# A decoder trunk on one core: the second mixer's two input projections as seven block products each

## The chip, the core and the metric

The kernel runs on one core of a Trainium2 chip. The metric is the device time of one execution in microseconds, 2145.35 in the median of three runs. TensorE (PE in the rows) multiplies, VectorE (DVE) and GpSimd (POOL) do elementwise work, ScalarE (ACT) does copies, scalings and functions, and SyncE (SP) issues nearly all DMAs. SBUF is the on-chip memory, PSUM the accumulators of TensorE, in eight banks of 128 x 512 float32.

## The reference, cut to what matters

Two layers work on x of 1024 positions by 1024 features. Each has a mixer and a gated convolutional feed-forward block. The change concerns the second layer's mixer:

```python
def mixer_c(h, w_in_c, g_sgu, w_spatial, b_spatial, w_out_c):
    B, S, _ = h.shape
    z = jax.nn.gelu(h @ w_in_c)
    u, v = jnp.split(z, 2, axis=-1)
    v = rms_norm(v, g_sgu).reshape(B, S // SGU_CHUNK, SGU_CHUNK, N_GROUPS_C, GROUP_C)
    ws = w_spatial * jnp.tril(jnp.ones((SGU_CHUNK, SGU_CHUNK), dtype=w_spatial.dtype))
    sv = jnp.einsum('gts,bnsgc->bntgc', ws, v) + b_spatial.T[:, :, None]
    return (u * sv.reshape(B, S, D_SGU)) @ w_out_c
```

h is x after an RMS norm with a gain per feature. All arithmetic is float32.

## The kernel before

Every matrix product is computed in three matmuls. Each operand is split into a high part, rounded to the matmul's format, and a low part, the rest; high x high, high x low and low x high are added in PSUM. So each operand needs a copy that rounds (on ScalarE or GpSimd) and a subtraction (on VectorE or GpSimd) before TensorE can use it.

Work is written out by hand, engine by engine, in one order for each engine, with semaphores between them. An engine takes its instructions strictly in that order.

The feed-forward blocks use a 2x2 block scheme with seven products already; the stage around the change begins with the last steps (`D3`, eleven of them) of the first block's down projection. VectorE makes the low part of each step's operand (`d_lo`, L1910) and adds finished results to x (L1921). Between these it does, for each of the eight tiles of x and half of the positions, the low part of the mixer's operand (`act_lo`, L1930) and the running sum of squares (`acc`, L1975).

Then the mixer. `v_tile` computes v as 16 tiles of 128 positions by 512 features, each 8 x 3 matmuls, the gain and not yet the norm applied to x. The norm's factor per position (`rstd`) is found meanwhile and enters with the GELU on ScalarE (L2447), which is followed by a square that sums (L2450) for the second norm. `c_u` computes u as eight tiles of 128 features by 1024 positions, each 16 x 3 matmuls; two of them come before the spatial products, so that TensorE has work while v is normed (L2003), and six after. The 64 spatial products write to four slots of two banks in turn (L1368), and VectorE takes each slot with bias and gain (L2022). u is scaled by `rstd` (L2009), goes through GELU (L2458), gates v (L2014), and is split into `act_hi` and `act_lo` for the output projection (`WOC`).

The weights of v, u and the output projection arrive in 128 x 1024 tiles in `w_raw`. GpSimd makes high and low parts (L594, L597), a tile at a time, each released by a finished piece of TensorE's work. The scale, the operands `act_hi` and `act_lo`, and the weights' slots are made once for all tiles that read them.

Of the kernel before, what the change touches and what calls it, by code (L numbers as in the profile page):

```python
# [29 lines left out]
P = 128  # L30
# [63 lines left out]
def build(nc, xT, pos, consts, logmul, gains, wgu, bgu, wgl, w_in, w_out, w_u, w_v, w_outc, wsT, bsp,  # L94
          w_up, w_dn, conv, outT):
    with ExitStack() as ctx:
# [49 lines left out]
        cz = sb("cz", 184, [P, 2, S])  # L146
# [86 lines left out]
        s_eps = sem("eps_written")  # L233
# [73 lines left out]
        def raw_count(n, i):  # L307
            return sum(16 if kind == 3 else 32 for m, (kind, _) in enumerate(USES[:n]) if m % 8 == i)

        PER_FFN = {  # L310
# [4 lines left out]
            "dfb": tuple(32 * len(range(i, NBLK, 4)) for i in range(4)), "dsum": len(SUMS), "dhi": STEPS + NBLK, "dlo": STEPS + NBLK, "dk": STEPS, "dres": 0,  # L315
# [78 lines left out]
        class Csem:  # L394
            def __init__(self):
                self.slot = sem("c_v_weight_slot_used")
                self.vf = sem("c_v_gelu")
                self.vsq = sem("c_v_squares")
                self.rn = sem("c_rstd_rows")
                self.rnf = sem("c_rstd_rows_taken")  # L400
                self.t = sem("c_tiny_steps")
                self.ta = sem("c_tiny_act")
                self.vn = sem("c_v_normed")
                self.ws = sem("c_spatial_masked")
                self.ready = sem("c_result_ready")
# [31 lines left out]
        V_BANKS = (4, 5, 6, 0, 1, 2)  # L437
        WO_SLOT = (0, 1, 2, 3, 0, 1, 0, 1)
        SLOT = (3, 2, 0, 1)
        CU_SLOT = (3, 2)  # L440
        WOC_SLOT = (0, 1)
# [5 lines left out]
        R_V = R_F0  # L447
        R_CU = R_V + 2 * ST
        R_WOC = R_CU + KT
# [6 lines left out]
        def _(sp):  # L456
# [108 lines left out]
            for t in range(8):  # L565
                if t < 2:
                    sp.wait_ge(*past(f0.dlo, split_count(D3 * NBLK + 1)))
                plain(N_V + t, w_v[t])
                if t == 3:
                    sp.wait_ge(*past(f0.dk, STEPS))  # L570
                    sp.dma_start(bspb[:], bsp.partition_broadcast(P)).then_inc(s_cmx, 16)
                    sp.dma_start(wst[:], wsT).then_inc(s_cmx, 16)
            for m in range(KT):
                plain(N_CU + m, w_u[m])
            for m in range(KT):
                plain(N_WOC + m, w_outc[m])
# [11 lines left out]
        def _(pool):  # L588
# [86 lines left out]
            for t in range(4):  # L675
                plain(N_V + t, SLOT[t], past(f0.dlo, split_count(D3 * NBLK + (6, 7, 9, 8)[t])))
            for t in range(4):
                plain(N_V + 4 + t, SLOT[t], (C.slot, t + 1) if t < 3 else (s_proj, R_V + ST))
            for m in range(KT):
                plain(N_CU + m, CU_SLOT[m % 2], (C.slot, 4 + m) if m < 2 else (s_proj, R_CU + m - 1))  # L680
            plain(N_WOC, WOC_SLOT[0], (C.slot, 6))
            plain(N_WOC + 1, WOC_SLOT[1], (s_proj, R_CU))
            with pool.Fori(0, (KT - 2) // 2) as i:
                for t in range(2):
                    looped(N_WOC + 2 + t, i, 2, WOC_SLOT[t], (s_proj, i * 2 + (R_WOC + t + 1)))
# [116 lines left out]
        def _(pe):  # L802
# [366 lines left out]
            def residual(O, base, first):  # L1169
                for m in range(first, KT):  # L1170
                    if m >= 4:
                        pe.wait_ge(O.added, m - 3)
                    elif O is WOC:
                        pe.wait_ge(C.free, 13 + m)
                    project(slot2(m), WO_SLOT[m] if O is WO else WOC_SLOT[m % 2], base + m + 1, O.lo if m == 0 else None,
                            O.used if m == KT - 1 else None)
# [122 lines left out]
            def v_tile(half, st, ks=range(KT)):  # L1299

                n = 8 * half + st
                bank = V_BANKS[n % 6]
                if n < 6 and ks[0] == 0:
                    pe.wait_ge(*past(f0.xadd, (16, 16, 16, 17, 17, 18)[n]))
                if n == 4:
                    pe.wait_ge(CN.lo, 2 * KT)
                if n >= 6 and ks[0] == 0:
                    pe.wait_ge(C.vf, n - 5)
                out = ps[:, bank, :]
                for k in ks:  # L1310
                    i, kk = k // 2, k % 2
                    slot = SLOT[i]
                    if st == 0:
                        pe.wait_ge(s_wsplit, N_V + 4 * half + i + 1)
                    if n == 0:
                        pe.wait_ge(CN.lo, k + 1)
                    cols = slice(kk * HALF, (kk + 1) * HALF)
                    pcols = slice(st * P, (st + 1) * P)
                    pe.matmul(out, act_hi[:, k, pcols], w_hi[:, slot, cols], start=(k == 0), stop=False)
                    pe.matmul(out, act_hi[:, k, pcols], w_lo[:, slot, cols], start=False, stop=False)  # L1320
                    ins = pe.matmul(out, act_lo[:, k, pcols], w_hi[:, slot, cols], start=False, stop=(k == KT - 1))
                    if k == KT - 1:
                        ins.then_inc(s_proj, 1)
                    elif st == ST - 1 and kk == 1:
                        ins.then_inc(C.slot, 1)
# [5 lines left out]
            for h in range(2):  # L1331
                pe.wait_ge(*past(f0.hacc[h], KT - 1))
            for h in range(2):
                ins = pe.matmul(ps[:, 3 + 4 * h, :], ones[:], acc[:, LAST[h]], start=True, stop=True)
            ins.then_inc(norms[2].sum.sem, 1)
            v_tile(0, 3)
            v_tile(0, 4)
            pe.wait_ge(*past(norms[2].rstd, 1))
            for st in range(ST):
                ins = pe.matmul(ps[:, 7, st:st + 1], rstd[0:1, st * P:(st + 1) * P], ones[0:1, 0:1], start=True, stop=True)  # L1340
            ins.then_inc(C.rn, 1)

            for k in range(0, KT, 2):
                for st in range(5, ST):
                    v_tile(0, st, (k, k + 1))
            for k in range(0, KT, 2):
                for st in range(3):
                    v_tile(1, st, (k, k + 1))
            for st in range(3, ST):
                v_tile(1, st)  # L1350

            def c_u(r, m):
                if r >= 4:
                    pe.wait_ge(C.free, r - 3)
# [23 lines left out]
        def _(dve):  # L1378
# [426 lines left out]
            def ffn(F, layer, norm, nxt, last):  # L1805
# [153 lines left out]
                if last:  # L1959
                    return  # L1960
# [599 lines left out]
```

## Time and profile before

| | |
|---|---|
| runs shown | 2144.52, 2145.35, 2147.61 us |
| profiled execution, its own time | 2148.89 us |
| its span from first to last instruction | 2147.1 us |
| TensorE busy | 2103.5 us, 98% of the span |
| VectorE busy | 1486.9 us, 69% |
| ScalarE busy | 877.8 us, 41% |
| GpSimd busy | 882.1 us, 41% |

Times in the rows are microseconds from the span's start unless a column is a mean in ns. A busy share is an average over stages with different limits; for a change in one stage, that stage's rows count. A row's length is that of an instruction with its waiting inside the engine; matmuls overlap, so the distance between starts tells their cost.

### The profile page before, as it was taken

What the parts mean: (1) busy time and instruction counts of PE and PEld (TensorE: products, weight loads), DVE (VectorE), ACT (ScalarE), POOL (GpSimd) and SP (SyncE); (2) the same over time, 40 slices, a digit from 0 to 9 for tenths busy, and PEclk for the clock granted to TensorE, in tenths of its full rate; (3) what the DMA queues carried; (4) which work ended last, traced back from release to release, by engine and by line L of the source; (5) the groups of instructions that cost most, each with busy time, mean ns of one, the idle gap of its engine ahead of it and who ended that gap; (6) DMA issues with size and microseconds to landing.
All of it is one profiled execution on the core that took longest, in us unless ns stands there. A gap on an engine that the chain in (4) does not pass through costs nothing.

```text
span 2147.1 us, 26169 instructions
## 1 busy us (share of the span) xinstructions
PE 2103.5 (98%) x10190; PEld 1710.9 (80%) x10190; DVE 1486.9 (69%) x1663; ACT 877.8 (41%) x1122; POOL 882.1 (41%) x459
## 2 busy tenths in 40 slices
PE   8999899999999999999999999999999999999997
PEld 5878677767788888888888888888788888888886
DVE  6659865573796767767798803337967767686987
ACT  4231234352554444445344431025544444444444
POOL 4323211122387776772000333433776777730000
PEclk9999999999999999999999999999999999999999
DMA  4111000003322222214986111113222222239872
GB/s 167 40 30 40 30 21 21 21 21 118 118 82 86 89 89 85 82 70 159 389 297 252 59 40 40 43 46 128 79 88 79 81 76 89 89 107 378 311 282 79
DMA packets 95100, 236.10 MB, mean 110 GB/s; under 512 B 10082, under 2 KB 12419, under 8 KB 94979
## 3 DMA queue, kind: packets, MB, share of 16 engines
q1 hardware_dynamic: 93106, 229.70, 30.0%
q10 hardware_dynamic: 1872, 4.74, 0.6%
q8 instruction: 81, 1.33, 0.3%
q14 instruction: 41, 0.33, 0.0%
HBM read 198.75 MB, written 35.65 MB: 109 GB/s over the span
## 4 chain that ended last, share of the span: by engine, by line
PE 85%; DVE 9%; ACT 2%; issue 2%; DMA 2%; SPq 0%; DVEq 0%; ACTq 0%
PE ps L1214 12%; PE ps L1216 11%; PE ps L1215 11%; PE ps L1248 6%; PE ps L1250 6%; PE ps L1251 6%; PE ps L809 5%; PE ps L812 5%; PE ps L815 5%; PE ps L1019 2%; PE ps L1021 2%; PE ps L1020 2%; DMA d_ring<-g_kept 2%; PE ps L1100 1%; PE ps L1120 1%
## 5 line engine op out<-in xcount | busy, mean ns | idle before, releaser
L594 POOL TENSOR_TENSOR w_hi<-w_raw,ones 128x1024 fp32r<-128x1024 f32 x56 | 112.6, 2011 | 776.4 <-PE ps L815 235.6
L1214 PE MATMUL ps<-t_hi,w_hi 128*128 128x512 f32 x672 | 263.9, 393 | 1.9 <-ACT snap L2323 1.5
L1216 PE MATMUL ps<-t_hi,w_lo 128*128 128x512 f32 x672 | 261.7, 389 | 0.0
L1215 PE MATMUL ps<-t_lo,w_hi 128*128 128x512 f32 x672 | 261.6, 389 | 0.0
L1248 PE MATMUL ps<-d_hi 128*128 128x512 f32 (+1 forms) x640 | 244.7, 382 | 0.9 <-DVE d_lo L1910 0.7
L1251 PE MATMUL ps<-d_hi,d_lo 128*128 128x512 f32 (+1 forms) x640 | 243.9, 381 | 0.0
L1250 PE MATMUL ps<-d_lo,d_hi 128*128 128x512 f32 (+1 forms) x640 | 243.9, 381 | 0.0
L640 POOL TENSOR_TENSOR w_lo<-w_sum,w_hi 128x1024 fp32r<-128x1024 f32 x84 | 232.7, 2780 | 23.9 <-ACT w_hi L2326 23.9
L640 POOL TENSOR_TENSOR w_lo<-w_raw,w_hi 128x1024 fp32r<-128x1024 f32 x84 | 158.4, 1885 | 175.3 <-ACT w_hi L2326 157.5
L1214 PE MATMUL ps<-act_hi,w_hi 128*128 128x512 f32 x504 | 196.2, 389 | 0.7 <-POOL w_lo L640 0.7
L1215 PE MATMUL ps<-act_lo,w_hi 128*128 128x512 f32 x504 | 196.1, 389 | 0.0
L1216 PE MATMUL ps<-act_hi,w_lo 128*128 128x512 f32 x504 | 196.1, 389 | 0.0
L809 PE MATMUL ps<-act_hi,w_hi 128*128 128x512 f32 x592 | 185.2, 394 | 2.7 <-DVE act_lo L1408 1.3
L812 PE MATMUL ps<-act_lo,w_hi 128*128 128x512 f32 x592 | 182.5, 389 | 0.0
L815 PE MATMUL ps<-act_hi,w_lo 128*128 128x512 f32 x592 | 182.3, 389 | 0.0
L1214 PEld LDWEIGHTS ps<-t_hi,w_hi 128*128 128x128 f32 x672 | 126.1, 188 | 36.1 <-ACT snap L2323 10.3
L597 POOL TENSOR_TENSOR w_lo<-w_raw,w_hi 128x1024 fp32r<-128x1024 f32 x56 | 149.7, 2673 | 4.4
L2326 ACT ACTIVATE w_hi<-w_sum 128x1024 fp32r<-128x1024 f32 x84 | 89.1, 1061 | 151.5 <-PE ps L1216 111.0
L2310 ACT ACTIVATE ps<-fz,cw 128x1024 f32<-128x1024 f32 x88 | 105.6, 1202 | 108.1 <-DVE fz L1875 100.9
L1216 PEld LDWEIGHTS ps<-t_hi,w_lo 128*128 128x128 f32 x672 | 126.1, 188 | 26.5
L1215 PEld LDWEIGHTS ps<-t_lo,w_hi 128*128 128x128 f32 x672 | 126.2, 188 | 25.6
L1867 DVE TENSOR_TENSOR fz<-ps,snap 128x512 f32<-128x512 f32 x40 | 27.7, 692 | 167.2 <-PE ps L1216 167.2
(307 smaller groups left out, 4530.7 us busy)
## 6 DMA issues: line engine op xcount, KB each, us to landing
w_raw<-w_up SPq DMA_DIRECT2D x44, 1024.0 KB, 4.9
d_ring<-w_dn SPq DMA_DIRECT2D x146, 256.0 KB, 7.8
d_ring<-g_kept SPq DMA_DIRECT2D x124, 256.0 KB, 9.3
g_kept<-gst SPq DMA_DIRECT2D x44, 512.0 KB, 2.6
w_raw<-w_in SPq DMA_DIRECT2D x24, 512.0 KB, 3.6
chain_a<-g_kept SPq DMA_DIRECT2D x44, 256.0 KB, 8.9
x_kept<-x SPq DMA_DIRECT2D x16, 512.0 KB, 8.6
x<-x_kept SPq DMA_DIRECT2D x16, 512.0 KB, 10.2
```

The lines of the kernel that those rows point to most:

```text
L594: pool.tensor_tensor(w_hi[:, slot, :], w_raw[:, parity, :], ones[:, 0:1].to_broadcast([P, 1024]), ALU.mult).then_inc(s_whi, 1)
L597: pool.tensor_tensor(w_lo[:, slot, :], w_raw[:, parity, :], w_hi[:, slot, :].bitcast(F32), ALU.subtract).then_inc(s_wsplit, 1)
L640: pool.tensor_tensor(w_lo[:, slot, cols].rearrange("p (a j c) -> p a j c", j=4, c=P), src, w_hi[:, slot, cols].bitcast(F32).rearrange("p ( ...
L809: pe.matmul(out[:, cols], wh, act_hi_k[:, cols], start=first, stop=False)
L812: pe.matmul(out[:, cols], wh, act_lo_k[:, cols], start=False, stop=False)
L815: ins = pe.matmul(out[:, cols], wl, act_hi_k[:, cols], start=False, stop=last)
L1214: pe.matmul(out, wh, bh, start=(fresh and j == 0), stop=False, skip_group_check=True)
L1215: pe.matmul(out, wh, bl, start=False, stop=False, skip_group_check=True)
L1216: ins = pe.matmul(out, wl, bh, start=False, stop=(j == 3), skip_group_check=True)
L1248: pe.matmul(out, w[:, 0, wcols], w[:, 1, cols], start=(s == 0 and i not in (D6, D7)), stop=False, skip_group_check=True)
L1250: pe.matmul(out, w[:, 0, wcols], g[:, 1, cols], start=False, stop=False, skip_group_check=True)
L1251: return pe.matmul(out, g[:, 0, wcols], w[:, 1, cols], start=False, stop=(s == NBLK - 1), skip_group_check=True)
```

## The change

Both input projections are cut in 2 x 2 blocks: even and odd tiles of the 1024 features of x (with the gain), two halves of the positions, two halves of the outputs. Seven products of such blocks, added with signs, give the four blocks of the result. Products 0 to 6 make v, 7 to 13 make u. In each seven the left operands are, in order, B11, B21, T1, T2, T3, B22, T4 (`C_KINDS`): three blocks of x and four sums of blocks; four of the right operands are sums of blocks of weights, others are blocks as loaded.

A product is 48 matmuls: four PSUM banks, four feature tiles, three matmuls each. The loop over products is outermost. For each product the operand of x (`c_t`, two buffers) and that of the weights (`w_hi`, `w_lo`, two pairs of slots) are made anew: ScalarE writes both high parts, VectorE the low part of x's operand, GpSimd that of the weights. GpSimd also forms the sums of weights (128 x 2048, ten of them), VectorE those of x (`t1_raw` to `t4_raw`). Results that are used twice are copied out of PSUM by ScalarE (`c_snap_v`, `c_snap_u`) and added back by VectorE (`c_add_v`, `c_add_u`). Weights arrive in blocks of 1 MB, some twice.

The spatial products come after product 8 and have two slots instead of four. The output projection's weights take the slots that products 12 and 13 leave, and the splits of its operand wait for these products too.

```diff
+            def c_product(n, banks=None):
+                pe.wait_ge(C.wl, 2 * n + 2)
+                pe.wait_ge(C.tl, c_lows(n))
+                for b in banks or c_order(n):
+                    c_bank_free(n, b)
+                    for j in range(4):
+                        c_step(n, b, j)
...
-            for k in range(0, KT, 2):
-                for st in range(3):
-                    v_tile(0, st, (k, k + 1))
...
+            c_product(1, (1,))
+            for n in range(2, 9):
+                c_product(n)
+            pe.wait_ge(C.t, 6 + ST)
             for g in range(KT):
-                r = 2 + g
-                if r >= 4:
-                    pe.wait_ge(C.free, r - 3)
+                pe.wait_ge(*(c_add(8, 2 * g + 1) if g < 2 else (C.free, g)))
...
+            for n in range(9, 14):
+                c_product(n)
...
+            def c_add_weights(dst, a, b, op):
+                pool.tensor_tensor(dst, a, b, op).then_inc(C.pool, 1)
...
+                    else:
+                        pool.wait_ge(C.wh, 2 * n + half - 1)
+                    pool.tensor_tensor(w_lo[:, c_slot(n, half), :], src, w_hi[:, c_slot(n, half), :].bitcast(F32),
+                                       ALU.subtract).then_inc(C.wl, 1)
...
+            def c_low_of_sums(n):
+                for i in range(2):
+                    js = slice(2 * i, 2 * i + 2)
+                    dve.wait_ge(C.th, c_lows(n - 1) + i + 1)
+                    dve.tensor_tensor(c_t[:, n % 2, 1, js, :], c_raw_of(n)[:, js, :], c_t[:, n % 2, 0, js, :].bitcast(F32),
+                                      ALU.subtract).then_inc(C.tl, 1)
+
+            def t1_raw(v, i):
+                j, t = (2, 3, 0, 1)[i], c_sums[v]
+                dve.wait_ge(s_setup, 4)
+                dve.wait_ge(C.scaled, 8 * v + i + 1)
+                dve.scalar_tensor_tensor(t[:, j, :], x[:, 2 * j, LAST[0]], carry[:, j:j + 1], t[:, j, :], ALU.mult, ALU.add
+                                         ).then_inc(C.traw, 1)
...
+            def c_high_of_sums(n):
+                raw = c_sums[n // 7] if C_KINDS[n % 7] in (T1, T3) else c_keep
+                act.wait_ge(C.traw, 16 * (n // 7) + {2: 4, 3: 8, 4: 12, 6: 16}[n % 7])
+                act.wait_ge(*c_all(n - 2))
...
+            def c_weights_high(n):
+                act.wait_ge(*C_READY[n])
+                if n >= 2:
+                    act.wait_ge(*c_all(n - 2))
...
+            for b in c_order(1):
+                c_gelu_v(1, b)
+            c_weights_high(3)
+            c_high_of_sums(3)
```

`C.wl` and `C.tl` count finished low parts of weights and of x, `C.wh` high parts of weights, `C.traw` finished sums of x, and `c_all(n)` stands for the end of product n.

What this does to the engines' order is seen at three places. The first is GpSimd from the first weights of u on: before, high and low parts of a tile in turn, each pair released by TensorE.

```order
L594 TENSOR_TENSOR w_hi<-w_raw,ones 128x1024 [waits c_v_weight_slot_used,w_loaded0]
L597 TENSOR_TENSOR w_lo<-w_raw,w_hi 128x1024 [waits w_hi_done]
L594 TENSOR_TENSOR w_hi<-w_raw,ones 128x1024 [waits c_v_weight_slot_used,w_loaded1]
L597 TENSOR_TENSOR w_lo<-w_raw,w_hi 128x1024 [waits w_hi_done]
L594 TENSOR_TENSOR w_hi<-w_raw,ones 128x1024 [waits projected,w_loaded0]
```

With the change, the same engine from product 8's low parts on (`w_raw` and the `c_w` are blocks of weights; L740 are sums of blocks):

```order
L752 TENSOR_TENSOR w_lo<-w_raw,w_hi 128x1024 [waits c_weights_high] x2
L740 TENSOR_TENSOR w_raw<-c_w_106,w_raw 128x2048 [waits ffn_dfb0,ffn_dfb2,c_weights_low]
L740 TENSOR_TENSOR c_w_106<-w_raw,c_w_105 128x2048 [waits c_weight_sums_and_first_high]
L752 TENSOR_TENSOR w_lo<-w_raw,w_hi 128x1024 [waits c_weights_high] x2
L752 TENSOR_TENSOR w_lo<-c_w_106,w_hi 128x1024 [waits c_weights_high] x2
L740 TENSOR_TENSOR c_w_105<-c_w_105,w_raw 128x2048 [waits ffn_dfb0,c_weights_low]
```

The high parts have left GpSimd, and sums of twice the size stand between the low parts. The second place is VectorE from the scaling of v to the spatial results; before:

```order
L2003 TENSOR_SCALAR vs<-vs,tiny 128x8x128 [waits c_tiny_steps]
L2003 TENSOR_SCALAR vs<-vs,tiny 128x8x128 x7
L2009 TENSOR_TENSOR cz<-ps,rstd 128x1024 [waits projected] x2
L2022 SCALAR_TENSOR_TENSOR vs<-ps,gain,bspb 128x1024 [waits c_result_ready] x8
L2014 TENSOR_TENSOR vs<-vs,cz 128x1024 [waits c_u_gelu,c_result_taken]
```

And with the change (L2195 adds product 8 to a copied one, L1935 and L1946 are sums of x, L1928 a low part):

```order
L2185 TENSOR_SCALAR vs<-vs,tiny 128x8x128 x7
L2195 TENSOR_TENSOR c_end<-ps,c_end 128x512 [waits c_products_copied,c_products] x2
L1935 SCALAR_TENSOR_TENSOR c_sums_109<-x,carry,c_sums_109 128x512 [waits c_x_scaled,setup_done] x4
L2195 TENSOR_TENSOR c_end<-ps,c_end 128x512 [waits c_products_copied,c_products]
L1946 SCALAR_TENSOR_TENSOR c_keep<-x,gain,c_sums_109 128x512 [waits c_operand_low,c_operand_sums] x2
L2195 TENSOR_TENSOR c_end<-ps,c_end 128x512 [waits c_products_copied,c_products]
L2223 SCALAR_TENSOR_TENSOR vs<-ps,gain,bspb 128x1024 [waits c_rstd_rows_and_spatial_ready] x4
L1928 TENSOR_TENSOR c_t<-c_sums_109,c_t 128x1024 [waits c_operand_high] x2
```

Six sums of x and four additions now stand between the scaling and the first spatial result. The third place is VectorE at the start of the output projection; before, the splits stand together, ahead of the last tile of u:

```order
L2014 TENSOR_TENSOR vs<-vs,cz 128x1024 [waits c_u_gelu]
L1694 TENSOR_TENSOR act_lo<-vs,act_hi 128x1024 [waits woc_hi] x7
L2009 TENSOR_TENSOR cz<-ps,rstd 128x1024 [waits c_gated,projected]
L2014 TENSOR_TENSOR vs<-vs,cz 128x1024 [waits c_u_gelu]
L1694 TENSOR_TENSOR act_lo<-vs,act_hi 128x1024 [waits woc_hi]
```

With the change, from the last of product 12's gates on (L2204 scales product 13, L2210 gates, L1799 splits):

```order
L2210 TENSOR_TENSOR vs<-vs,c_mid 128x512 [waits c_gelu] x2
L2204 TENSOR_TENSOR c_end<-ps,rstd 128x512 [waits c_gated,c_products]
L1799 TENSOR_TENSOR act_lo<-vs,act_hi 128x1024 [waits c_products,woc_hi]
L2210 TENSOR_TENSOR vs<-vs,c_end 128x512 [waits c_gelu]
L2204 TENSOR_TENSOR c_end<-ps,rstd 128x512 [waits c_gated,c_products]
L1799 TENSOR_TENSOR act_lo<-vs,act_hi 128x1024 [waits c_products,woc_hi] x2
L2210 TENSOR_TENSOR vs<-vs,c_end 128x512 [waits c_gelu]
```

The first split now comes behind product 12's gates and the first scaling of product 13, and all splits alternate with scalings and gates.

## Rows read from the trace of the kernel before

**Rows 1.** Stage table, 1210.38 to 1405.5 us: length, then busy us per engine.

```profile
sum 195.12, PE 194.34 PEld 162.21 DVE 69.02 ACT 51.86 POOL 61.86; mean PE 64.78 PEld 54.07 DVE 23.01 ACT 17.29 POOL 20.62
```

**Rows 2.** TensorE in order of time, first v tile: start, length, instruction.

```profile
1210.15 0.39 PE L1251 MATMUL ps<-d_hi,d_lo 128*128 128x512 f32 x1
1210.38 0.39 PE L1319 MATMUL ps<-w_hi,act_hi 128*128 128x512 f32 x1
1210.61 0.39 PE L1320 MATMUL ps<-w_lo,act_hi 128*128 128x512 f32 x1
```

**Rows 3.** TensorE in order of time, last v tile and first u tile.

```profile
1302.46 0.39 PE L1320 MATMUL ps<-w_lo,act_hi 128*128 128x512 f32 x1
1302.68 0.39 PE L1321 MATMUL ps<-w_hi,act_lo 128*128 128x512 f32 x1
1303.85 0.74 PE L809 MATMUL ps<-act_hi,w_hi 128*128 128x512 f32 x2 [0.78 <-ACT vs L2447]
```

**Rows 4.** GpSimd in order of time, before the mixer's start.

```profile
1188.76 3.28 POOL L597 TENSOR_TENSOR w_lo<-w_raw,w_hi 128x1024 fp32r<-128x1024 f32 x1
1191.99 2.35 POOL L594 TENSOR_TENSOR w_hi<-w_raw,ones 128x1024 fp32r<-128x1024 f32 x1
1194.42 2.73 POOL L597 TENSOR_TENSOR w_lo<-w_raw,w_hi 128x1024 fp32r<-128x1024 f32 x1
```

**Rows 5.** GpSimd and VectorE in order of time, in u.

```profile
1351.28 1.90 POOL L594 TENSOR_TENSOR w_hi<-w_raw,ones 128x1024 fp32r<-128x1024 f32 x1 [20.85 <-PE ps L815]
...
1353.26 2.39 POOL L597 TENSOR_TENSOR w_lo<-w_raw,w_hi 128x1024 fp32r<-128x1024 f32 x1
...
1353.52 3.20 DVE L2014 TENSOR_TENSOR vs<-vs,cz 128x1024 f32<-128x1024 f32 x1 [1.13 <-ACT cz L2458]
```

**Rows 6.** VectorE in order of time, before the mixer's start.

```profile
1167.30 1.22 DVE L1910 TENSOR_TENSOR d_lo<-chain_b,d_hi 128x1024 fp32r<-128x1024 f32 x1
...
1182.56 0.69 DVE L1975 TENSOR_TENSOR acc<-acc,sq 128x512 f32<-128x512 f32 x1
...
1189.69 1.21 DVE L1921 TENSOR_TENSOR x<-x,ps 128x1024 f32<-128x1024 f32 x1
...
1192.51 2.38 DVE L1975 TENSOR_TENSOR acc<-acc,sq 128x512 f32<-128x512 f32 x1
1194.81 3.42 DVE L1910 TENSOR_TENSOR d_lo<-chain_a,d_hi 128x1024 fp32r<-128x1024 f32 x1
1198.15 0.74 DVE L1930 SCALAR_TENSOR_TENSOR act_lo<-x,gain,act_hi 128x512 fp32r<-128x512 f32 x1
```

**Rows 7.** Groups by line and shape, 1180 to 1420: count, busy us, mean ns.

```profile
L1368 PE MATMUL ps<-wst,vs 128*128 128x128 f32 x128 | 14.5, 275 | 0.0
L2022 DVE SCALAR_TENSOR_TENSOR vs<-ps,gain,bspb 128x1024 f32<-128x1024 f32 x8 | 10.3, 1284 | 4.1 <-PE ps L1368 4.1
L2003 DVE TENSOR_SCALAR vs<-vs,tiny 128x1024 f32<-128x1024 f32 x8 | 5.4, 750 | 0.0
```

**Rows 8.** GpSimd in order of time, in the feed-forward block.

```profile
721.81 1.30 POOL L660 TENSOR_TENSOR w_sum<-w_raw 128x512 f32<-128x512 f32 x1
```

**Rows 9.** Groups of ScalarE by line and shape, 1180 to 1420.

```profile
L2447 ACT ACTIVATE vs<-ps,tiny 128x512 f32<-128x512 f32 x16 | 11.0, 685 | 47.6 <-PE ps L1321 40.6 <-DVE tiny L1985 7.0
L2450 ACT ACTIVATE sq<-vs 128x512 f32<-128x512 f32 x16 | 10.1, 633 | 0.5
L2366 ACT ACTIVATE d_hi<-chain_a 128x1024 fp32r<-128x1024 f32 x6 | 6.4, 1060 | 4.9 <-PE ps L1251 4.9
```

**Rows 10.** DMA issues, whole span: count, size, median us to landing.

```profile
w_raw<-w_up SPq DMA_DIRECT2D x44, 1024.0 KB, 4.9
```

**Rows 11.** In order of time: the norm's first matmul and its last step.

```profile
1226.70 0.59 PE L1334 MATMUL ps<-acc,ones 128*128 128x512 f32 x1
...
1235.86 1.22 DVE L1396 SCALAR_TENSOR_TENSOR rstd<-sq,rstd 128x1024 f32<-128x1024 f32 x1
```

**Rows 12.** Stage table in the attention: busy us per engine (PE, PEld, DVE, ACT, POOL), then granted clock.

```profile
260.00:264.00 4.00, 0.00 (x0) 0.00 (x0) 3.97 (x3) 0.00 (x0) 1.72 (x1) 0.86 0.28 71
264.00:268.00 4.00, 3.28 (x10) 2.80 (x11) 3.90 (x12) 0.60 (x1) 0.00 (x0) 0.50 0.15 60
268.00:272.00 4.00, 4.00 (x15) 3.20 (x15) 1.20 (x1) 0.00 (x0) 0.00 (x0) 0.78 0.00 0
```

More of the change, by code:

```diff
@@ L1296, in _ @@
             ffn(f0, norms[1], WO)
[L1299 to L1325, printed above, removed]
@@ L1328, in _, with c_bank_free @@
-            for k in range(0, KT, 2):
-                for st in range(3):
-                    v_tile(0, st, (k, k + 1))
[L1331 to L1337, printed above, removed]
+            def c_bank_free(n, b):
+                if n == 0:
+                    pe.wait_ge(*past(f0.xadd, 16))
+                elif n == 1:
+                    pe.wait_ge(*past(f0.xadd, 18))
+                    pe.wait_ge(*past(norms[2].var, 1))
+                elif n == 2:
+                    pe.wait_ge(*c_add(1, b))
+                    pe.wait_ge(C.free, 1)
+                elif n == 7:
+                    pe.wait_ge(C.gelu, 12 + b + 1)
+                elif n == 8:
+                    pe.wait_ge(*c_add(5, b))
+                elif n == 9:
+                    pe.wait_ge(C.free, KT if b < 2 else KT + 1)
+                else:
+                    pe.wait_ge(*{3: c_snap, 4: c_snap, 5: c_snap, 6: c_add}[n % 7](n // 7 * 7 + {3: 0, 4: 3, 5: 2, 6: 4}[n % 7], b))
@@ new lines, in c_step @@
+            def c_step(n, b, j):
+                first, last = j == 0 and n % 7 in C_FIRST, j == 3
+                th, tl = c_t[:, n % 2, 0, j, :], c_t[:, n % 2, 1, j, :]
+                if n < 7:
+                    pos, slot, cols = slice(b * P, (b + 1) * P), c_slot(n, j // 2), slice(j % 2 * HALF, (j % 2 + 1) * HALF)
+                    steps = ((th[:, pos], w_hi[:, slot, cols]), (th[:, pos], w_lo[:, slot, cols]), (tl[:, pos], w_hi[:, slot, cols]))
+                else:
+                    slot, c = c_slot(n, b // 2), b % 2 * HALF + j * P
+                    steps = ((w_hi[:, slot, c:c + P], th), (w_hi[:, slot, c:c + P], tl), (w_lo[:, slot, c:c + P], th))
+                for i, (fixed, moved) in enumerate(steps):
+                    ins = pe.matmul(c_bank(n, b), fixed, moved, start=first and i == 0, stop=last and i == 2,
+                                    skip_group_check=True)
+                if last:
+                    ins.then_inc(C.prod, 1)
@@ L1338, in _ @@
+            c_product(1, (2, 3, 0))
             pe.wait_ge(*past(norms[2].rstd, 1))
+            pe.wait_ge(*c_add(1, 2))
             for st in range(ST):
[L1340 to L1348, printed above, removed]
@@ L1369, in _ @@
-                ins.then_inc(C.ready, 1)
-            for m in range(2, KT):
-                c_u(8 + m, m)
+                    ins = pe.matmul(slot2(g % 2)[:, n * P:(n + 1) * P], vs[:, g, n, :], wst[:, g, :], start=True, stop=True)
+                ins.then_inc(C.rows, 1)
+            for n in range(9, 14):
+                c_product(n)
             residual(WOC, N_WOC, 0)
@@ L2433, in half_square @@
+            def half_square(F, h, i, k):
+                cols = LAST[h]
                 if i >= 3:
```

618 lines of the change are left out of this document (458 added, 160 removed).

## The prediction

> **What bounds the kernel now.** I read the stage table first: from the down projection's last matmul at 1210.38 us to the output projection at 1405.5, TensorE is busy in nearly every microsecond while VectorE works 69 of 195 and GpSimd 62 [rows 1]. Then the matmuls: they start 0.227 apart and the first v tile follows the down projection without a gap [rows 2], so a matmul that goes is a matmul's time saved. The list of TensorE's own rows shows one hole: 0.9 us at 1302.9, while ScalarE finishes a GELU [rows 3]. So the stage is TensorE's, and the other engines are cover. The change spends that cover, so I looked last at what VectorE and GpSimd do to each other [rows 4 to 6].
>
> **What is removed.** v and u are 768 matmuls of 512 columns; seven products of eight leave 672. 96 x 0.2267 = 21.8 us go, and with the 0.9 hole 22.7. The 64 spatial products stay, 14.3 us when nothing holds them [rows 7]. One product is 48 matmuls, 10.9 us. That is all the time in which the next product's operands must be made: ScalarE's high parts, VectorE's and GpSimd's low parts, sums of weights on GpSimd, sums of x on VectorE. The weights' high part moves from GpSimd (1.9 each) to ScalarE.
>
> **What the operands cost** (from start to start of rows that follow one another, some 0.1 less than a row's length). GpSimd's low part of 128x1024 took 2.39 alone [rows 5]; its sum of 128x512 took 1.30 [rows 8], from which I estimate 4.6 for 128x2048 (2.39 - 1.30 more per 512, pitch taken off). ScalarE: 1.0 for 1024 columns, 0.5 to 0.6 for 512, 1.32 for a GELU with its square [rows 9]. VectorE: 1.15 for 1024, 0.6 for 512 and 0.65 with a scalar factor [rows 6].
>
> **The port.** While GpSimd runs, a VectorE instruction with two SBUF inputs waits for GpSimd's instruction to end, and GpSimd's next one waits for it. At 1192.51 an addition of 0.6 took 2.38: GpSimd's row from 1191.99 ends at 1194.34, and the addition 0.55 later; GpSimd's row of 1194.42 then took 2.73 in place of 2.39 [rows 4, 6]. At 1353.52 a gate of 1.2 took 3.20 for the same reason [rows 5]. With one input from PSUM it isn't held: 1.21 at 1189.69, in the midst of it [rows 6]. So the two alternate, one instruction each. The Trainium skill says so too ("SBUF — State Buffer", section "SBUF: two separate sides"): the pair of ports is a lock, held for a whole instruction. The trace agrees; the rule speaks against this change, which fills both queues with such instructions.
>
> A bound that needs no order: from the end of product 8 to that of product 13 TensorE has 14.3 + 5 x 10.9 = 68.8 us. GpSimd has 10 low parts (23.5) and 3 of the 4 sums (13.8; the first may fall into product 8), VectorE two-input work of 36.6 (16 sums of x at 0.65, lows 9.2 + 2.6, 12 scalings and 12 gates at 0.6): 73.9 on one port. It can't fit; 5.1 us must show even in the best order.
>
> **The walk.** I laid each engine's rows in their new order with these durations: an instruction starts when its engine is free and its wait is over, and port users alternate. Each wait of TensorE, with what is queued behind it:
>
> *Seam, 5.8.* The loads for the first two sums may go when VectorE's low part of 1167.30 is done [rows 6], so their 2 MB are in by about 1176 (1 MB took 4.9 [rows 10]). Sums of 4.6 then hold VectorE twice where before nothing did, and GpSimd's four w_hi/w_lo instructions hold it four times more. The low part that TensorE needs at 1202.2 (three steps of 12 matmuls, 2.72 each, before 1210.38) was done at 1198.2 [rows 6] and comes at 1206.6, 4.4 late; behind it wait the additions of squares, which end at 1224.3, while TensorE would reach their sum at 1210.4 + 8.2 = 1218.5: 5.8, the first 4.4 within it.
>
> *Products 2 to 7, 11.9.* Product 2: the norm takes 10.4 from its sum to rstd, as before [rows 11], to 1234.8; then low, low of x, low, low of x alternate (2.3 + 1.15 + 2.3 + 1.15) and two small VectorE steps free a bank, to 1242.6 with handovers; TensorE is there at 1241.5: 1.1. Product 3: ScalarE does four GELUs with squares (5.3), two weight and two operand highs (3.9) before the last two lows (4 on the port): 13.3 against 10.9, 2.4. Product 4: GpSimd's sum gets the port between the last low and the first of four operand sums, then its lows between the others: 4.6 + 2.35 + 2.35 + 4 x 0.65 = 11.9; two highs and lows follow (3.4): 15.1 in all from product 3's start, 4.2 late. Product 6: 0.9; product 7: 3.3, since its highs stand behind the GELUs of product 5 on ScalarE, and those behind VectorE's lows for 6. Products 5 and 8 are in time.
>
> *Spatial products, 11.0.* VectorE's order is: scale v, two additions, four sums of x, an addition, two sums, an addition, and only then the eight results. The sums of x meet two weight sums and two lows (2 x 4.6 + 2 x 2.35 + 4 x 0.65 = 16.5, from 7.7 before product 8's end, when the load for the first sum is in, which waits for product 8's lows); two more sums and two additions take 2.5, and the last, which frees banks 2 and 3, comes 11.2 after TensorE is ready for its first spatial product, which alone (1.8) can go. From there the loop takes 14.1 to the first matmul of product 9, as there are two results in flight and not four, 1.28 each [rows 7], with two lows (2.3) in the middle: 25.3 against 14.3.
>
> *Products 10 to 13, 14.0.* Product 10: 2.6 (scalings, four GELUs, then highs and alternating lows). Product 11: the gates wait for a sum (4.6), ScalarE's copies for the gates, its highs for the copies; the next sum gets the port between the two lows that product 11 needs: 10.2. Product 13: 1.2.
>
> *Output projection, 18.5.* When product 13 starts VectorE still has 16 instructions of 0.6 on the port, 8 more from PSUM and 8 splits of 1.15: 23.5. GpSimd has eight halves of output weights (4 x 1.9 + 4 x 2.35 = 17), which before met VectorE when it had little to do [rows 1, 5]. Together 39.2, little of it side by side: the last split is 39 after product 13's start. TensorE, which wants it at 10.9 + 7 x 1.36 = 20.4, ends 18.5 late. If GpSimd's halves came free this would be 3.
>
> *Clock, 5.0.* TensorE did nothing from 260 to 264; the granted clock was then 0.50 until 268 and 0.78 until 272 [rows 12], that is, at the 1.2 GHz level for much of it, which cost 3.28 x 0.5 + 4 x 0.22 = 2.5 of its work. I charge it twice, for product 11 and the output projection; after the seam and among the spatial products TensorE waits for others anyway. Bounds: 0 and 10.
>
> Sum: 5.8 + 11.9 + 11.0 + 14.0 + 18.5 + 5.0 - 22.7 = +43.5. The profiled execution took 2148.9; the median is 2145.35, 3.5 less, and the difference is the kernel's spread; so 2189.
>
> **An unknown.** Eight scalings of v read one SBUF tensor, at 0.75 for 1024 columns [rows 7]; no row has them beside GpSimd. The nearest held rows have two inputs, the unheld one in PSUM; I take no hold, 0. Held like the others, each would let one GpSimd instruction pass, so that they end at 1339.5 and not 1325.8; as the sums of x then come after GpSimd's work and not among it, 4.8 remain.
>
> **Rivals.** (1) The scalings are held too: 2194. The same page and section count an operation in a two-port mode as a user of the lock; the trace's double rate fits that, no run here shows it. (2) The port costs little here because VectorE's and GpSimd's work interleaves with gaps: without any hold the same walk leaves 8 us (3 at the spatial products, 3 at the output projection, 2 elsewhere), so 2145.4 - 22.7 + 8 = 2131, faster. It decides when the exposed waits stay under 22.7; the spatial and output terms alone are 29.5, and rows 4 to 6 speak against it. For it speaks that TensorE lost nothing at the same contention before 1210. (3) About half of it: stalls give slack, so that a late product lets the next catch up, and the port demand's excess of 5.1 is nearer the truth in u: about 2145.4 - 22.7 + 35 = 2158. (4) All is hidden: 2122.7; the port's 73.9 in 68.8 is against it.
>
> **How the numbers follow.** Forecast 0.50, scalings held 0.20, half 0.14, little 0.10, all hidden 0.03, near no change 0.03. Slower by over 0.2% (4.3 us, about what a measurement of this kernel can tell) 0.83, within 0.04, faster 0.13. Low end: between rival 3 and no change, 2152, so that the two faster cases and a part of rival 3 are left out; high end: scalings held, all clock charges (+5) and some 13 for the handovers between engines, which the walk leaves out (a judgement): 2212.
>
> **What would show it.** Right: 672 matmuls in v and u at 0.227; VectorE's operand sums and gates at 2 to 5 us where GpSimd runs, its additions from PSUM at 0.6; TensorE idle ten microseconds after the first spatial product, before product 11, and at the output projection's first tile, with VectorE as releaser; before product 1 a gap of some 6. Wrong: GpSimd's sums far from 4.6; operand sums at 0.65 beside GpSimd; a stage shorter than 195 us.

## The result, and the profile after

The changed kernel takes 2185.80 us in the median of four runs (2184.91 to 2187.17), the kernel before 2144.99 of four (2144.52 to 2147.61): 1.0189 times as long, 95% interval 1.0176 to 1.0201. The forecast was 2189 and slower. The profiled execution took 2185.09, its span 2183.3, so 36.2 more than the span of before.

TensorE's rows that begin after an idle stretch, in order of time; in brackets the idle time ahead of the row and what ended it (`issue`: nothing that the profile shows). With five smaller ones these are all its waits from 1190 to 1470, where before there was one of 0.78 [rows 3]:

```profile
1202.35 0.79 PE L1353 MATMUL ps<-d_hi 128*128 128x512 f32 x1 [3.75 <-DVE d_lo L2065]
...
1252.55 0.47 PE L1432 MATMUL ps<-w_hi,c_t 128*128 128x512 f32 x1 [2.26 <-issue]
...
1267.33 0.47 PE L1432 MATMUL ps<-w_hi,c_t 128*128 128x512 f32 x1 [3.62 <-ACT vs L2719]
...
1304.34 1.19 PE L1432 MATMUL ps<-c_t,w_hi 128*128 128x512 f32 x2 [3.15 <-DVE c_t L1918]
...
1336.20 3.75 PE L1471 MATMUL ps<-wst,vs 128*128 128x128 f32 x16 [7.16 <-DVE c_end L2195]
...
1370.59 0.70 PE L1432 MATMUL ps<-c_t,w_hi 128*128 128x512 f32 x2 [2.73 <-issue]
...
1390.92 1.19 PE L1432 MATMUL ps<-c_t,w_hi 128*128 128x512 f32 x2 [7.57 <-DVE c_t L1928]
...
1439.29 1.19 PE L914 MATMUL ps<-act_hi,w_hi 128*128 128x512 f32 x2 [13.35 <-DVE act_lo L1799]
```

The reader sees a step of the down projection wait for VectorE, then products 3, 4 and 7, the first spatial product, products 10 and 11, and the output projection. The four longest all have VectorE behind them.

The stage table around them (length, busy us of PE, PEld, DVE, ACT, POOL, then the granted clock):

```profile
1190.00:1470.00 280.00, 232.38 (x1017) 189.55 (x1017) 218.53 (x181) 133.47 (x198) 133.42 (x44) 0.91 0.17 53
...
1204.00:1208.00 4.00, 4.00 (x11) 3.08 (x11) 4.00 (x6) 1.78 (x4) 0.00 (x0) 0.55 0.00 0
...
1336.00:1340.00 4.00, 3.75 (x16) 3.49 (x16) 4.00 (x8) 1.26 (x2) 0.00 (x0) 0.50 0.72 211
1340.00:1344.00 4.00, 2.72 (x12) 2.72 (x13) 2.42 (x3) 2.02 (x2) 0.00 (x0) 0.50 0.00 0
...
1392.00:1396.00 4.00, 4.00 (x12) 3.14 (x11) 3.58 (x2) 2.23 (x4) 4.00 (x2) 0.58 0.51 205
...
1440.00:1444.00 4.00, 4.00 (x13) 3.15 (x12) 4.00 (x6) 2.18 (x4) 0.00 (x0) 0.61 0.00 0
```

The same 280 us of the kernel before:

```profile
1190.00:1470.00 280.00, 279.22 (x1293) 232.48 (x1292) 114.85 (x98) 77.09 (x111) 102.44 (x45) 0.99 0.15 46
```

So TensorE is idle 280 - 232.38 = 47.6 us, before 0.8, and after most of the larger waits its clock is at 0.50, the 1.2 GHz level. Busy time times (1 - granted clock), summed over windows of 2 us, makes 14.6 us lost to the clock, before 1.7. The balance: 46.8 of waits and 12.9 of clock, less 21.8 for 96 matmuls, is 37.9. That is 1.7 more than the spans differ; as the stages around were 3.4 us less idle in this execution, the whole balance falls some 1.7 short.

Groups by line and shape, 1180 to 1460 (count | busy us, mean ns):

```profile
L2185 DVE TENSOR_SCALAR vs<-vs,tiny 128x1024 f32<-128x1024 f32 x8 | 18.3, 2354 | 0.0
L1928 DVE TENSOR_TENSOR c_t<-c_sums,c_t 128x1024 fp32r<-128x1024 f32 x8 | 18.0, 2286 | 2.7 <-ACT c_t L2687 2.7
L1952 DVE SCALAR_TENSOR_TENSOR c_sums<-x,gain,c_sums 128x512 f32<-128x512 f32 x8 | 16.2, 2088 | 0.0
...
L1935 DVE SCALAR_TENSOR_TENSOR c_sums<-x,carry,c_sums 128x512 f32<-128x512 f32 x8 | 6.4, 847 | 0.0
L1957 DVE SCALAR_TENSOR_TENSOR c_keep<-x,gain,c_keep 128x512 f32<-128x512 f32 x8 | 5.9, 736 | 0.0
L1946 DVE SCALAR_TENSOR_TENSOR c_keep<-x,gain,c_sums 128x512 f32<-128x512 f32 x8 | 5.5, 742 | 0.0
L2195 DVE TENSOR_TENSOR c_end<-ps,c_end 128x512 f32<-128x512 f32 x8 | 5.3, 678 | 0.7 <-PE ps L1432 0.7
...
L752 POOL TENSOR_TENSOR w_lo<-c_w,w_hi 128x1024 fp32r<-128x1024 f32 x20 | 55.0, 2770 | 98.4 <-ACT w_hi L2705 98.4
L740 POOL TENSOR_TENSOR c_w<-w_raw,c_w 128x2048 f32<-128x2048 f32 x2 | 10.4, 5209 | 0.1
```

Additions that read PSUM take 0.68 as always. Eight of the sums of x (L1952) take 2.1 in place of 0.65, the other 24 only 0.74 to 0.85; the scalings of v, 0.75 before [rows 7], take 2.35. One by one, with GpSimd's rows of the same time behind them:

```profile
1317.26 0.74 DVE L2185 TENSOR_SCALAR vs<-vs,tiny 128x1024 f32<-128x1024 f32 x1
...
1318.59 5.10 DVE L2185 TENSOR_SCALAR vs<-vs,tiny 128x1024 f32<-128x1024 f32 x1
1323.61 5.09 DVE L2185 TENSOR_SCALAR vs<-vs,tiny 128x1024 f32<-128x1024 f32 x1
1328.62 2.83 DVE L2185 TENSOR_SCALAR vs<-vs,tiny 128x1024 f32<-128x1024 f32 x1
1331.38 2.82 DVE L2185 TENSOR_SCALAR vs<-vs,tiny 128x1024 f32<-128x1024 f32 x1
1334.12 0.74 DVE L2185 TENSOR_SCALAR vs<-vs,tiny 128x1024 f32<-128x1024 f32 x1
...
1318.23 4.91 POOL L740 TENSOR_TENSOR w_raw<-c_w,w_raw 128x2048 f32<-128x2048 f32 x1 [6.20 <-DMA w_raw<-w_u]
1323.21 4.94 POOL L740 TENSOR_TENSOR c_w<-w_raw,c_w 128x2048 f32<-128x2048 f32 x1
1328.11 2.80 POOL L752 TENSOR_TENSOR w_lo<-w_raw,w_hi 128x1024 fp32r<-128x1024 f32 x1
1330.87 2.78 POOL L752 TENSOR_TENSOR w_lo<-w_raw,w_hi 128x1024 fp32r<-128x1024 f32 x1
```

Four scalings are as long as the four GpSimd instructions beside them, one each; as soon as GpSimd is done, the next takes 0.74. That is the hold of [rows 4 to 6], now on an instruction with one input in SBUF. The Trainium skill ("SBUF — State Buffer", section "SBUF: two separate sides") counts such an instruction in a two-port mode as a user of the lock; these rows agree.

A correction to the change's description and to two expectations below: GpSimd forms eight sums of weights, not ten.

### The profile page after: what moved, and what is told of

It reads as the page before. It is cut to its first block, busy times and chain, and to the rows that moved or that the text cites. A ratio compares the mean times of both kernels' runs of the same rounds, so it can differ in the third digit from the quotient of the medians.

```text
span 2183.3 us, 26252 instructions
## 1 busy us (share of the span) xinstructions
PE 2096.1 (96%) x10094; PEld 1701.1 (78%) x10094; DVE 1616.3 (74%) x1760; ACT 945.8 (43%) x1220; POOL 937.8 (43%) x465
## 4 chain that ended last, share of the span: by engine, by line
PE 77%; DVE 14%; ACT 4%; issue 4%; DMA 0%; DVEq 0%; SPq 0%; ACTq 0%
PE ps L1319 12%; PE ps L1320 11%; PE ps L1321 11%; PE ps L1353 6%; PE ps L1355 6%; PE ps L1356 6%; PE ps L914 3%; PE ps L917 3%; PE ps L920 3%; PE ps L1124 2%; PE ps L1126 2%; PE ps L1125 2%; PE ps L1205 1%; PE ps L1225 1%; DVE act_lo L1511 1%
## 5 line engine op out<-in xcount | busy, mean ns | idle before, releaser
L658 POOL TENSOR_TENSOR w_hi<-w_raw,ones 128x1024 fp32r<-128x1024 f32 x40 | 81.6, 2041 | 450.5 <-PE ps L1126 199.0
L704 POOL TENSOR_TENSOR w_lo<-w_raw,w_hi 128x1024 fp32r<-128x1024 f32 x84 | 158.3, 1884 | 175.8 <-ACT w_hi L2560 157.9
L1319 PE MATMUL ps<-act_hi,w_hi 128*128 128x512 f32 x504 | 196.3, 389 | 0.0
L1320 PE MATMUL ps<-act_lo,w_hi 128*128 128x512 f32 x504 | 196.2, 389 | 0.0
L1321 PE MATMUL ps<-act_hi,w_lo 128*128 128x512 f32 x504 | 196.1, 389 | 0.0
L914 PE MATMUL ps<-act_hi,w_hi 128*128 128x512 f32 x464 | 146.9, 398 | 15.8 <-DVE act_lo L1799 13.9
L1319 PEld LDWEIGHTS ps<-t_hi,w_hi 128*128 128x128 f32 x672 | 126.1, 188 | 36.5 <-ACT snap L2557 10.3
L917 PE MATMUL ps<-act_lo,w_hi 128*128 128x512 f32 x464 | 143.7, 391 | 0.0
L920 PE MATMUL ps<-act_hi,w_lo 128*128 128x512 f32 x464 | 143.4, 390 | 0.0
L1353 PEld LDWEIGHTS ps<-d_hi 128*128 128x128 f32 x640 | 121.0, 189 | 28.7 <-DVE d_lo L2065 5.1
```

Source lines behind the costliest of these rows:

```text
L704: pool.tensor_tensor(w_lo[:, slot, cols].rearrange("p (a j c) -> p a j c", j=4, c=P), src, w_hi[:, slot, cols].bitcast(F32).rearrange("p ( ...
L914: pe.matmul(out[:, cols], wh, act_hi_k[:, cols], start=first, stop=False)
L917: pe.matmul(out[:, cols], wh, act_lo_k[:, cols], start=False, stop=False)
L920: ins = pe.matmul(out[:, cols], wl, act_hi_k[:, cols], start=False, stop=last)
L1319: pe.matmul(out, wh, bh, start=(fresh and j == 0), stop=False, skip_group_check=True)
L1320: pe.matmul(out, wh, bl, start=False, stop=False, skip_group_check=True)
```

## The experiments

**Is it the hold?** GpSimd's instructions in the stage are kept, but from product 2 on, and in all sums of weights, they cover 64 columns only.

```diff
-                pool.tensor_tensor(dst, a, b, op).then_inc(C.pool, 1)
+                pool.tensor_tensor(dst[:, :, 0:16], a[:, :, 0:16], b[:, :, 0:16], op).then_inc(C.pool, 1)
...
+                    some = slice(0, 1024 if n < 2 else 64)
```

> The changed kernel with GpSimd's work in this stage cut to 64 of its columns: the ten sums of weights, the low parts of products 2 to 13, the high and low parts of the output projection's weights. Every instruction and every semaphore stays; only their length goes, so the rest of those operands is left unmade. Theory (the waits come from VectorE and GpSimd holding each other on their SBUF port): without a hold the walk of the prediction leaves 8 us of waits, 2145 - 22.7 + 8 = 2130, and VectorE's held rows (gates 6.4 for four, scalings 18.3 for eight, lows of sums 5 for two) fall to 2.7, 5.4 and 2.4. Rival (ScalarE's work for each product, or the order with products outermost and two PSUM slots, sets the waits): the gaps of TensorE stay nearly as they are, 2175 to 2186. Rival (one part only, the output projection's 13 us): 2170.

Measured: 2124.43 (2123.82 to 2125.08), ratio 0.9903 to the kernel before (0.9886 to 0.9919). TensorE's idle time in the 280 us is 2.7, the clock's loss 0. Groups of VectorE:

```profile
L1939 DVE TENSOR_TENSOR c_t<-c_sums,c_t 128x1024 fp32r<-128x1024 f32 x8 | 9.4, 1221 | 5.2 <-ACT c_t L2698 5.2
...
L2196 DVE TENSOR_SCALAR vs<-vs,tiny 128x1024 f32<-128x1024 f32 x8 | 5.5, 763 | 0.0
```

ScalarE, the order of products, the two PSUM slots and the loads are as they were, and with them alone nearly the whole gain of seven products would be there, so they aren't the cause by themselves. The run takes away GpSimd's own time together with the hold; the next ones separate the two.

**The sums of weights alone**, by the first hunk of that diff only.

> The changed kernel with only the ten sums of weights on GpSimd cut to 64 of 2048 columns; low parts and the output projection's weights whole. Some 10 x 4.9 = 49 us of GpSimd go, part of which was hidden. Theory (port): the gaps that a sum stands in go (seam 3.8, most of products 3 and 4's 5.9, product 7's 3.2 since its predecessors are earlier, two thirds of the spatial products' 9.7, product 11's 7.6), the output projection's 13 stays: about 27 us less, 2159. If the low parts alone fill the port: 2170 to 2180. Rival (ScalarE or order): no change, 2183 to 2187.

Measured: 2162.12 (2158.49 to 2163.25), ratio 1.0074 (1.0057 to 1.0091). Idle 28.7, clock 9.0. Eight sums carry 23.7 of the 61 us between this kernel and the one with GpSimd narrowed throughout. Of the waits that were expected to go, those ahead of the down projection's step and of product 4 are gone and product 11's is 0.80, but products 3 and 7 still wait 2.26 and 3.15; with the low parts narrowed as well, above, both were gone. The output projection's wait is unchanged:

```profile
1416.21 0.77 PE L914 MATMUL ps<-act_hi,w_hi 128*128 128x512 f32 x1 [13.17 <-DVE act_lo L1799]
```

**Are the scalings held, and what does it cost?** Two kernels: one moves the eight to ScalarE, the other lets GpSimd wait for them.

```diff
+            act.wait_ge(C.t, 6)
+            for st in range(ST):
+                act.activation(vs[:, :, st, :], vs[:, :, st, :], ACT.Copy, scale=tiny[:, 52 + st:53 + st]).then_inc(C.t, 1)
```

```diff
             pool.wait_ge(C.wl, 18)
+            pool.wait_ge(C.t, 6 + ST)
```

> The changed kernel with the eight scalings of v moved from VectorE to ScalarE (a copy with a scale per position, behind the copies of product 7 and ahead of the weights' high part of product 9). Theory (the scalings are held by GpSimd, one instruction each, and the sums of x behind them are held instead once they are gone): the first spatial product comes on time, 7 us earlier, but the sums of x then meet the two sums of weights, so that 4.8 remain as gain: 2181. If what is held after them costs nothing: 2186 - 7.2 - 1 for the clock = 2178. If the scalings were slow on their own and not held, or the spatial products wait for something else: 2185 to 2187, or later by ScalarE's eight of 1.0.

> The changed kernel with GpSimd waiting for the eight scalings of v before its first sum of weights of u, so that they run with GpSimd idle; everything else as it was. Theory (a scaling that reads one SBUF tensor is held by GpSimd like one that reads two): the eight take 5.4 to 6 in place of 18.3, and the first spatial product is on time; GpSimd starts its sums some 4 later and the sums of x alternate with them, as the prediction's walk had it: 2180 to 2187. Rival (the scalings are slow here for a reason of their own, such as v's place in SBUF or its strides): they stay at 15 to 18, and with GpSimd 13 later the time is 2195 or more.

Measured: 2182.32 (2180.43 to 2183.78) on ScalarE, 2184.80 (2183.79 to 2186.85) with GpSimd waiting. The second one's VectorE rows:

```profile
1315.45 5.39 DVE L2186 TENSOR_SCALAR vs<-vs,tiny 128x1024 f32<-128x1024 f32 x8
...
1323.35 13.24 DVE L1936 SCALAR_TENSOR_TENSOR c_sums<-x,carry,c_sums 128x512 f32<-128x512 f32 x4
```

And its TensorE rows, from the first spatial product on:

```profile
1327.98 1.95 PE L1472 MATMUL ps<-wst,vs 128*128 128x128 f32 x16
1339.17 6.10 PE L1472 MATMUL ps<-wst,vs 128*128 128x128 f32 x34 [9.24 <-DVE c_end L2196]
```

With GpSimd silent the same eight instructions, on the same data, take 5.39 in place of 18.27: held, and not slow. But the four sums of x behind them then take 13.24 in place of 2.72, and although the first spatial product now goes on time, TensorE waits 9.2 right behind it, in place of 7.2 ahead of it. The hold goes to whatever VectorE runs while GpSimd works, so taking it off one group gains 3.5 and 1.0, not its 12.9, and the 1.0 is within the spread of the runs. TensorE's idle time didn't fall at all, 48.1 and 48.3 for 47.6; what fell is the clock's loss, to 9.7 and 13.0 from 14.6.

**The clock.** 44 spare matmuls fill most of the output projection's wait.

```diff
+                    if O is WOC and m == 0:
+                        for i in range(44):
+                            pe.matmul(ps[:, 0, 0:P], wst[:, 0, :], wst[:, 1, :], start=i == 0, stop=i == 43,
+                                      skip_group_check=True)
```

> The changed kernel with 44 spare matmuls of 128x128 (0.224 us each, 9.9 in all) on TensorE between product 13 and the output projection, in a PSUM bank that is free by then; their result is overwritten. They fill the 13.4 us for which TensorE waits there; no other engine sees them. Theory (TensorE's clock is at its lower level after an idle stretch, and what it then does takes twice as long): the granted clock is 1.00 or nearly so when the output projection starts, in place of 0.5 to 0.72 over its first five microseconds, and 2 us are saved, 2184. Rival (the clock falls for another reason, or the splits bound the first tile anyway): same time within 0.5, and the granted clock may or may not change.

Measured: 2185.54 (2185.25 to 2189.15), no gain. The fill ended at 1435.2, the first split came nearly at its old time, and 3.54 of waiting were left; the granted clock was still 1.00 from 1432 to 1436, but 0.92 and 0.66 in the next 8 us. The run doesn't tell the worth of a kept clock, since it wasn't kept.

**The output projection's weights later.** GpSimd makes only the first tile ahead of the splits.

```diff
-                plain(N_WOC + m, WOC_SLOT[m], c_all(12) if m < 2 else c_all(13) if m < 4 else (s_proj, R_WOC + m - 1))
+                plain(N_WOC + m, WOC_SLOT[m], c_all(12) if m < 1 else (WOC.lo, 5) if m < 2 else (WOC.lo, KT) if m < 4 else (s_proj, R_WOC + m - 1))
```

> The changed kernel with GpSimd making only the first tile of the output projection's weights when product 12 is done; the second waits for five splits of the operand, the third and fourth for all eight. Nothing else moves. Theory (the eight halves hold VectorE's gates, scalings and first splits, one each): six of the eight holds go from ahead of the first split, which comes some 7 us earlier, and so does the output projection: TensorE's wait of 13.4 falls to about 6, 2178. Rival (VectorE is late there by its own 32 instructions and ScalarE's GELUs, not by the hold): 2184 to 2186, or later if the second tile's weights are then late.

Measured: 2179.27 (2178.30 to 2180.45). The wait falls from 13.35 to 4.83, the first split starts at 1429.5 and not 1437.9, with VectorE's instructions and their order unchanged:

```profile
1430.86 0.76 PE L914 MATMUL ps<-act_hi,w_hi 128*128 128x512 f32 x1 [4.83 <-DVE act_lo L1799]
```

Here GpSimd's results are not needed early; that they were made early held VectorE. This is the hold without GpSimd's own lateness.

**Toward a version that is faster.** First, work taken off the port or moved to where VectorE isn't late (core of the edit; `c_sum` is VectorE's sum of weights).

```diff
-            c_add_weights(c_w[3], c_w[2], c_w[3], ALU.add)
...
+            c_sum(c_w[3], c_w[2], c_w[3], ALU.add)
...
-            for b in range(4):
-                c_gelu_v(5, b)
             c_weights_high(7)
             for j in range(4):
                 c_high_of_x(7, j)
+            for b in c_order(5):
+                c_gelu_v(5, b)
```

> The changed kernel with work taken off the port or moved to where VectorE is not late: six of the eight sums of weights go from GpSimd (4.9) to VectorE (about 2.3), the other two run beside the spatial results, which read PSUM; four of the eight scalings of v go to ScalarE; the output projection's weights as in the run that defers them; on ScalarE the high parts for products 3, 6, 7, 10 and 13 come ahead of GELUs that nothing waits for. Theory (the waits are holds in places where VectorE is late, and can be scheduled away): waits of 47.6 fall to some 18 and the clock's loss of 14.6 to some 4: 2123 + 18 + 4 = 2145, within 2135 to 2155. Rival (the port's whole work is the bound, and waits that go in one place come back in the next): 2165 to 2180.

Measured: 2149.83 (2148.44 to 2151.76), ratio 1.0021 (1.0012 to 1.0031). Idle 18.7, clock 7.0: 36 of the 41 us are back. The moves were made together, so what each of them gave isn't shown, beyond the 6.5 of the deferred weights above. Then five more moves of order:

> The kernel of the run before (work moved off the port), whose waits are still 18.7 us and whose clock loss is 7.0, with five more moves of order, nothing left out. (a) The first sum of weights goes ahead of the norm on VectorE and the low parts of product 2 behind rstd, so that product 2 doesn't wait 3.2. (b) The weights' high part of product 8 comes ahead of one GELU. (c) For products 10 to 12 VectorE makes low parts, sums of x and sums of weights before it scales and gates product 8. (d) ScalarE makes the high parts of the first two tiles of the output projection's weights, GpSimd only the low parts, in place of four halves. Theory (each remaining wait is a hold or a chain that can be moved): waits fall to 6 to 9 and the clock's loss to 2 or 3: 2123 + 10 = 2133, within 2129 to 2142, below the kernel before. Rival (the port's work is now the bound in u, so that waits only move): 2145 to 2152.

Measured: 2150.40 (2148.15 to 2151.74), a miss by 17. The moves did what they were for (product 2's wait fell from 3.15 to 0.79), but product 11 now waited for ScalarE's copies of product 10, which I had left behind copies that wait for gates, and those for a sum of weights, its load and GpSimd:

```profile
1365.95 0.77 PE L1422 MATMUL ps<-c_t,w_hi 128*128 128x512 f32 x1 [12.86 <-ACT c_mid L2789]
```

> The kernel of the run before with one new wait undone: ScalarE's copies of product 10, which free the banks of product 11, stood behind VectorE's gates of product 8, and TensorE waited 12.9 us for them. They now go ahead of what waits for the gates, and the gates ahead of the last sum of weights; nothing is left out. Theory (that wait was the whole of what the run before didn't gain): it falls to about 1, the next products wait about 1 each, the output projection up to 5, the clock loses 3: 2137, within 2132 to 2144. Rival (the port is the bound in u, the wait moves on to products 12 and 13): 2145 to 2150.

Measured: 2146.34 (2144.20 to 2148.97), ratio 1.0000 (0.9991 to 1.0010), outside the range expected: the 12.9 became 3.3, and products 12 and 13 wait 1.1 and 2.4, the output projection 3.8. So both were partly right, and the waits left stood beside GpSimd's low parts. Last, most of these low parts go to VectorE, with two more moves of order.

```diff
+            def c_weights_low(n):
...
+                    dve.tensor_tensor(w_lo[:, c_slot(n, half), :], src, w_hi[:, c_slot(n, half), :].bitcast(F32),
+                                      ALU.subtract).then_inc(C.wl, 1)
...
-            c_low(11)
-            c_low(12)
-            c_low(13)
```

> The kernel of the run before, which equals the kernel before in time, with the low parts of the weights of products 11 to 13 and of the first two tiles of the output projection taken from GpSimd to VectorE (1.15 each in place of 2.4 and a hold of 2.4), the last sum of weights ahead of the gates, and product 11's scalings behind product 13's low parts. Nothing is left out. Theory (a GpSimd instruction that runs beside a busy VectorE costs VectorE its whole length, so that VectorE is better off doing it itself): the waits before products 11, 12 and 13 (3.3, 1.1, 2.4) go, that of the output projection falls from 3.8 to some 3, and the clock loses 1 in place of 3: 2146 - 9 = 2137, within 2133 to 2142. Rival (VectorE's own time is the bound from product 10 on, and ten instructions more make it later): 2146 to 2152.

Measured: 2138.83 (2138.06 to 2140.59), ratio 0.9964 to the kernel before (0.9951 to 0.9978): faster than both, by 7.5 and 47. The low parts and the two moves came together, so the 7.5 isn't shown to be the low parts' alone. Idle 11.7, clock 3.0. What VectorE pays for the work itself, and the largest wait that is left:

```profile
L1920 DVE TENSOR_TENSOR w_lo<-c_w,w_hi 128x1024 fp32r<-128x1024 f32 x6 | 7.1, 1220 | 0.4 <-ACT w_hi L2725 0.4
L1914 DVE TENSOR_TENSOR c_w<-c_w,w_raw 128x2048 f32<-128x2048 f32 x2 | 4.6, 2281 | 0.0
...
1391.45 0.77 PE L896 MATMUL ps<-act_hi,w_hi 128*128 128x512 f32 x1 [3.69 <-DVE act_lo L1781]
```

## Why the prediction was right, and where it was not

| term | predicted, us | measured, us |
|---|---|---|
| matmuls and the old hole | -22.7 | -22.6 |
| seam | 5.8 | 3.8 |
| products 2 to 7 | 11.9 | 9.9 |
| spatial products | 11.0 | 9.8 |
| products 10 to 13 | 14.0 | 10.3 |
| output projection | 18.5 | 13.9 |
| clock | 5.0 | 12.9 |
| sum | 43.5 | 38.0 |

Measured waits are idle times of TensorE's rows (13.9 is 13.35 and a second of 0.55), the clock is 14.6 less the 1.7 of before.

*Right.* 672 matmuls are there, 0.227 apart at full clock. The mechanism is the hold: but for the two places named below, the waits stand where the walk put them, in the same order of size, and go with GpSimd's length. The estimate of 4.6 for GpSimd's sum holds too: 4.61 in the kernel where it waits for the scalings. Rivals 2 to 4 fall, since waits and clock cost 60 us and not 8, 35 or none. The case of rival 2, no hold, is the narrowed kernel: 2124.4 for 2131, since the 8 us of waits that the walk left are 2.7.

*The unknown went the other way.* The step "I take no hold, 0" for the scalings of v failed; they are held, as rival 1 had it. But rival 1's price of 4.8 failed too: against the kernel with GpSimd waiting, being held costs 1.0, within the spread. That kernel is the walk's own case, sums of x held and scalings not, and its waits at the spatial products are 10.5 for 11.0, with 9.2 behind the first of them, as the forecast had it. In the changed kernel it is the reverse: the wait stands ahead of the first one, and it is much the same, 9.8, as the hold only changes place.

*Mis-sized.* The five terms of waits are too large by 13.6 together (61.2 for 47.6). The walk let nearly every VectorE instruction of the port meet a GpSimd one, where 24 of the 32 sums of x were hardly held. (Its sum for product 4 is off as well: 11.9 and 3.4 make 15.3, not 15.1.) At the seam the two sums held VectorE for 5.11 each, as it had it, and the low part came 3.75 after TensorE wanted it, for 4.4 (1202.3 for 1206.6, in an execution that was 3.6 ahead of the one before by then). The squares were in time, so that the gap before product 1 is missing. At the output projection the first split came 22.8 after product 12's end at 1415.2, a wait of 13.35, and from there the splits ran unheld, since GpSimd had ended at 1436.3. Product 13 waited for nothing.

*The clock* is the term furthest off: 12.9, beyond its upper bound of 10. I charged two events and held that after the seam and among the spatial products TensorE waits for others anyway. The windows show the 1.2 GHz level after six waits (3.75, 3.15, 7.16, 2.73, 7.57 and 13.35), the seam and the spatial products among them, and there TensorE is busy for most of the time at 0.50. Two waits, of 2.26 and 3.62, were not followed by it. So the 3 us by which the forecast missed are two errors of 13.6 and 7.9 that offset, and a rest: the difference of the medians, 40.8, is 4.6 larger than that of the profiled spans, as the profiled execution of before was the slowest shown. That the forecast came so close is in part luck.

*The bound that needs no order*, 73.9 on one port in 68.8, holds only while GpSimd makes what it makes. It is too high as a bound, too: it counts product 12's scalings and gates (4.8), which nothing needs by product 13's end and most of which ran behind it here. On VectorE a low part takes 1.22 and a sum 2.28, about half of GpSimd's 2.39 [rows 5] and 4.61, and they hold no other VectorE instruction. From product 8's end to product 13's the changed kernel takes 97 us, and the last one 73.

## What to carry to other kernels

Before a change hands work to GpSimd, list what VectorE runs beside it: each GpSimd instruction can cost VectorE its whole length, whether or not anyone waits for GpSimd's result, and the hold passes to the next instruction if only one group is moved. Where VectorE sets the end, it does such work itself in half the time, or GpSimd's part is put beside VectorE instructions that read PSUM or behind the last one that matters. Add the clock to waits of some microseconds: six of the eight above 2 us cost 14.6 us here beyond their own length, the two others nothing, and no run shows which will.

## What the runs showed that I had not expected

The hold isn't always one instruction for one. In the kernel that equals the one before (2146.34), four scalings with two SBUF inputs ran in 2.49, unheld, while a GpSimd row of 2.4 that had started ahead of them took 5.76; it ended only after VectorE had paused for 0.38, and the next VectorE instruction was held, 2.43 for some 0.7. A GpSimd instruction that comes while VectorE runs without a pause may wait several of its instructions:

```profile
1350.25 2.49 DVE L2210 TENSOR_TENSOR c_end<-c_end,rstd 128x512 f32<-128x512 f32 x4
1353.12 2.43 DVE L2216 TENSOR_TENSOR vs<-vs,c_end 128x512 f32<-128x512 f32 x1 [0.38 <-ACT c_end L2794]
...
1349.24 5.76 POOL L753 TENSOR_TENSOR w_lo<-c_w,w_hi 128x1024 fp32r<-128x1024 f32 x1 [11.39 <-ACT w_hi L2714]
```

When GpSimd yields and when not stays open; no run was made for it.
